# Hybrid encoder layer in split fp32: fold buffers split in place, loads in order of use, two splits moved, first up products by token halves

## The edit

The folded sum and difference are both written to `eo_raw`, a ring of two that holds the low parts afterwards; the difference no longer overwrites `xfold`, which is free once the sums are made. Loads of projection weights and fold blocks come ahead of the small constants, and those of `wo` later. The gain and the split of the Fourier weights (`wf`) are made in the loop; the pooling weights are split right after it; the turned blocks (`at`) are split ahead of the pooling sums. The two first up steps run the high weights on each token half, and the low weights once on both. GpSimd's two additions for a row's mean square become one VectorE operation. A dummy ScalarE operation comes first, and TensorE's first product of zeros is cut into six of 128 columns. Buffers of `wo`, `w13` and `w2` are placed anew.

```diff
+    eo_raw, eo_lo = in_place("eo", AT_EO, [P, EO, 2, D])      # EO = 2
+    (eo_hi,) = place(nc, AT_EO + 8 * K * EO, ("eo_hi", [P, 2, 2, D], F32R))
...
         def fold_load(j):
             if j >= XF:
-                sp.wait_ge(flo, 2 * (j - XF) + 2)
+                sp.wait_ge(fsum, 2 * (j - XF) + 2)
...
         fold_load(2)
+        w_load(3)
+        fold_load(3)
+        trig_load(2)
         sp.dma_start(wconv[:, :, :], t["w_conv"]).then_inc(conv_ld, 16)
...
+        w_load(4)
+        fold_load(4)
         sp.dma_start(dft[:, :, :], t["dft"]).then_inc(mixc_ld, 16)
         sp.dma_start(wf[:, :, :], t["w_fourier"]).then_inc(mixc_ld, 16)
-        w_load(3)
-        trig_load(2)
-        fold_load(3)
-        w_load(4)
-        fold_load(4)
         wf_load(0)
         w_load(5)
         fold_load(5)
         wf_load(1)
-        wo_load(0)
+        sp.dma_start(wp_raw[:, :, :], ...).then_inc(wp_ld, 16)
         w_load(6)
         fold_load(6)
+        wo_load(0)
         wo_load(1)
-        wo_load(2)
         w_load(7)
         fold_load(7)
...
     @block.scalar
+        nc.scalar.activation(first[:, :], x_ext[:, 0, D:D + 1], ACT.Square)
...
-            if i + 2 < NF:
-                fold_square(i + 2)
             if Z[i][0] == BZ:
                 conv_hi(Z[i][1])
...
+            if i + 2 < NF:
+                fold_square(i + 2)
+            if i in (5, 6):
+                wf_split(i - 5)
+        wp_split()
         w_split(10)
...
+        w_split(11)
         conv_hi(1)
-        for c in range(FC):
-            wf_split(c)
-        w_split(11)
         z_out(9)
-        for i in range(2):
+        for i in range(CT):
             wo_split(i)
...
     @block.vector
             if side == 0:
                 dve.wait_ge(frs, j + 1)
-                if j >= 1:
-                    dve.wait_ge(flo, 2 * (j - 1) + 1)
-            else:
-                dve.wait_ge(fsum, 2 * j + 1)
-            nc.vector.scalar_tensor_tensor(out=(fold_e[:, :], a)[side], in0=b, scalar=q_f[:, j:j + 1], in1=a,
+                if j >= EO:
+                    dve.wait_ge(dft_mm, j - EO + 1)
+            nc.vector.scalar_tensor_tensor(out=eo_raw[:, j % EO, side, :], in0=b, scalar=q_f[:, j:j + 1], in1=a,
...
+        def row_sum(ss, n, squares, summed):
+            dve.wait_ge(squared, squares + 2 * n + 2)
+            nc.vector.scalar_tensor_tensor(out=ss[:, n, 0:1], in0=ss[:, n, 0:1], scalar=eps[:, 0:1], in1=ss[:, n, 1:2],
+                                           op0=ALU.add, op1=ALU.add).then_inc(summed, 1)
...
             z_out(i + 1)
+            if i == 4:
+                for c in range(FC):
+                    wf_gain(c)
+            elif i in (6, 7):
+                wf_split(i - 6)
         w_split(10)
+        wp_split()
         conv_lo(1)
-        for c in range(FC):
-            wf_gain(c)
         w_split(11)
-        for c in range(FC):
-            wf_split(c)
-        pool_sums()
         for side in range(2):
             at_split(side)
+        pool_sums()
+        wo_split(0)
         z_out(10)
         pool_rest()
...
     @block.tensor
+        def up_high(f, n):
+            pe.wait_ge(w13l, f + 1)
+            for w in range(2):
+                out, hi, _ = up_parts(f, w)
+                for k in range(KT):
+                    if f == 0 and w == 0 and k % 4 == 0:
+                        pe.wait_ge(xfl, 2 * n + k // 4 + 1)
+                    nc.tensor.matmul(out[:, n, :, :]..., hi[:, k, :], xf[:, k, n, :, :]..., start=(n == 0 and k == 0), stop=False)
+        def up_low(f):
+            for w, done in enumerate((up1_mm, up3_mm)):
+                out, _, lo = up_parts(f, w)
+                for k in range(KT):
+                    ins = nc.tensor.matmul(out[:, :, 0, :], lo[:, k, :], xf[:, k, :, 0, :], start=False, stop=(k == KT - 1))
+                ins.then_inc(done, 1)
...
-        up(0, [0])
-        up(1, [0])
-        up(0, [1])
+        up_high(0, 0)
+        up_high(1, 0)
+        mid_turn(1)
+        up_high(0, 1)
+        up_low(0)
+        up_high(1, 1)
+        up_low(1)
```

More of the change, by code:

```diff
@@ L71 @@
 XF = 3
+EO = 2
 EDGE = 8
@@ L87 @@
 AT_FOLD = 40 * K
[L88 to L97, removed]
+AT_EO = 64 * K + 256
+AT_TRIG = 96 * K + 256
+AT_XT = 100 * K + 256
+AT_W = 119 * K + 256
+AT_WF = 143 * K + 256
+AT_EXT = 159 * K + 256
+AT_RAW = 171 * K + 512
+AT_C = 179 * K + 512
+AT_END = 190 * K + 512
 class Alloc:
@@ L134, in program @@
     (ident, wconv, pscale, power, half_eps, pw_f, q_f, ss_e, rs_e, ss_f, ss_n, rs_n, ss_o, rs_o, g_col, inv_w, edge,
-     mean, tab, mix_hi, mix_lo, junk, wp_hi) = place(
+     mean, tab, mix_hi, mix_lo, junk, wp_hi, first) = place(
         nc, AT_SMALL, ("ident", [P, P]), ("wconv", [P, CT, 3]), ("pscale", [P, CT]), ("power", [P, 4]),
@@ L140, in program, with in_place @@
         ("tab", [P, 4, 2, P]), *pair("mix", [P, FC, 2, P]), ("junk", [P, 2, D + 1], BF16),
-        ("wp_hi", [P, len(POOL_BLOCKS), P], F32R))
+        ("wp_hi", [P, len(POOL_BLOCKS), P], F32R), ("first", [P, 1]))
     minus_half, eps = half_eps[:, 0:2], half_eps[:, 2:4]
+    def in_place(name, start, shape):
+        return place(nc, start, (f"{name}_raw", shape)) + place(nc, start, (f"{name}_lo", shape, F32R))
     ys_hi, ys_lo = place(nc, AT_YS, *pair("ys", [P, KT, OWN]))
     (xfold,) = place(nc, AT_FOLD, ("xfold", [P, XF, 2, D + 1]))
-    (fold_e,) = place(nc, AT_FE, ("fold_e", [P, D]))
-    fh, fl = place(nc, AT_FH, *pair("fold", [P, 2, 2, D]))
+    eo_raw, eo_lo = in_place("eo", AT_EO, [P, EO, 2, D])
+    (eo_hi,) = place(nc, AT_EO + 8 * K * EO, ("eo_hi", [P, 2, 2, D], F32R))
     trig_hi, trig_lo = place(nc, AT_TRIG, *pair("trig", [P, 2, 2, P]))
     xT_hi, xT_lo = place(nc, AT_XT, *pair("xT", [P, KT, EXT]))
-    def in_place(name, start, shape):
-        return place(nc, start, (f"{name}_raw", shape)) + place(nc, start, (f"{name}_lo", shape, F32R))
     w_hi = [place(nc, AT_W + 8 * K * n, (f"w{n}_hi", [P, KT, P], F32R))[0] for n in range(ZR)]
@@ L164, in program @@
         ("X", [P, BW]), ("yc", [P, 2, OWN]))
-    zeros, ones, g_row = place(nc, AT_END, ("zeros", [P, 512]), ("ones", [1, P]), ("g_row", [1, D]))
-    wo_hi = [place(nc, AT_FOLD + 8 * K + 4 * K * n, (f"wo{n}_hi", [P, D], F32R))[0] for n in range(KT)]
+    zeros, ones, g_row = place(nc, AT_END, ("zeros", [P, P]), ("ones", [1, P]), ("g_row", [1, D]))
+    wo_hi = [place(nc, at, (f"wo{n}_hi", [P, D], F32R))[0] for n, at in enumerate(
+        (AT_EXT, AT_EXT + 4 * K, AT_EXT + 8 * K, AT_EO + 16 * K, AT_EO + 20 * K, AT_EO + 24 * K, AT_EO + 28 * K, AT_TRIG))]
     wo_raw, wo_lo = zip(*[in_place(f"wo{n}", at, [P, D]) for n, at in enumerate(
-        (AT_END, AT_END + 4 * K, AT_END + 8 * K, AT_EXT, AT_EXT + 4 * K, AT_EXT + 8 * K, AT_RAW, AT_RAW + 4 * K))])
+        (AT_END, AT_END + 4 * K, AT_END + 8 * K, AT_END + 12 * K, AT_EO - 8 * K, AT_EO - 4 * K, AT_RAW, AT_RAW + 4 * K))])
     win_a, win_b = place(nc, AT_FOLD, ("win_a", [P, CT, EXT]), ("win_b", [P, CT, EXT]))
     (xm,) = place(nc, AT_FOLD, ("xm", [P, 2, D]))
[L172 to L175, removed]
+    at_hi, at_lo = place(nc, AT_EO, *pair("at", [P, KT, 2, P]))
+    (ab_sb,) = place(nc, 48 * K, ("ab_sb", [P, 2, D]))
+    pr, pr_lo = in_place("pr", 48 * K, [P, CT, OWN])
+    (pr_hi,) = place(nc, 51 * K, ("pr_hi", [P, CT, OWN], F32R))
     fa, fb = place(nc, AT_XT, ("fa", [P, FC, 2, P]), ("fb", [P, FC, 2, P]))
@@ L178, in program @@
     (ab_hi,) = place(nc, AT_XT + 8 * K, ("ab_hi", [P, FC, 2, OWN], F32R))
-    w13_hi, w13_lo = zip(*[place(nc, at, *pair(f"w13_{s}", [P, 2, KT, P])) for s, at in enumerate((AT_W, 80 * K, AT_EXT))])
+    w13_hi, w13_lo = zip(*[place(nc, at, *pair(f"w13_{s}", [P, 2, KT, P])) for s, at in enumerate((AT_W, AT_EO, AT_EXT))])
     w13_raw = [place(nc, at, (f"w13_raw{s}", [P, 2, KT, P]))[0]
                for s, at in enumerate((AT_W + 16 * K, AT_WF, AT_WF + 8 * K, AT_END, AT_YS))]
-    w2_hi, w2_lo = zip(*[place(nc, at, *pair(f"w2_{s}", [P, D])) for s, at in enumerate((48 * K, 56 * K))])
+    w2_hi = [place(nc, at, (f"w2_{n}_hi", [P, D], F32R))[0] for n, at in enumerate((56 * K, AT_RAW + 4 * K))]
+    w2_lo = [place(nc, at, (f"w2_{n}_lo", [P, D], F32R))[0] for n, at in enumerate((60 * K, AT_END + 12 * K))]
     w2_raw = [place(nc, at, (f"w2_raw{s}", [P, D]))[0]
@@ L186, in program @@
     (g_ffn,) = place(nc, AT_C, ("g_ffn", [P, D]))
-    (xn,) = place(nc, 96 * K, ("xn", [P, 2, D]))
+    (xn,) = place(nc, 48 * K, ("xn", [P, 2, D]))
     (xf,) = place(nc, AT_XT, ("xf", [P, KT, 2, 2, P], F32R))
     g1, sil, g3, hf, h_hi, h_lo, g_fin = place(
-        nc, 64 * K, ("g1", [P, 2, OWN]), ("sil", [P, 2, OWN]), ("g3", [P, 2, OWN]), ("hf", [P, 2, OWN]),
+        nc, AT_EO + 16 * K, ("g1", [P, 2, OWN]), ("sil", [P, 2, OWN]), ("g3", [P, 2, OWN]), ("hf", [P, 2, OWN]),
         *pair("h", [P, 2, OWN]), ("g_fin", [P, D]))
@@ L216, in program @@
                                      "ys_h", "ys_l"))
-    o_mm, xm_done, nsum, nms, nrs, nnorm, ntr, xfh, xfl = (
```

(118 more changed lines are left out.)

10 lines of the change are left out of this document (3 added, 7 removed).

## What the kernel has to compute

```python
def reference(x, ...):                      # x (1, 2048, 1024) float32, one layer
    z = rmsnorm(x, g_mix) @ w_in            # 1024 -> 1792
    b_gate, c_gate, h, u_f, u_p = split(z)  # 384, 384, 384, 256, 384
    y_a = b_gate * conv3(c_gate * h)                       # over the tokens
    y_b = einsum(real(fft2(u_f, axes=(token, head_dim))), w_fourier)
    y_c = einsum(centred_mean(u_p, windows 2, 4, 8, 16) - u_p, w_pool) * pool_scale
    x = x + concat(y_a, y_b, y_c) @ w_out
    n = rmsnorm(x, g_ffn)
    x = x + (silu(n @ w1) * (n @ w3)) @ w2                 # 1024 -> 2816 -> 1024
    return rmsnorm(x, g_final)
```

## Where the time went without the edit

| | |
|---|---|
| time, median of 3 | 335.8 us |
| profiled execution | 335.84 us |
| span of its slowest core | 334.0 us |
| TensorE busy | 305.7 us (92%) |
| VectorE busy | 225.8 us (68%) |
| ScalarE busy | 183.8 us (55%) |
| share of TensorE in the chain that ended last | 62% |
| share of the load of xfold in that chain | 12% |
| share of VectorE in that chain | 11% |

### Its profile

The page is one execution under the profiler, slowest core; times in us unless marked ns, Lnnn a source line. Parts: engine busy times, 40 slices in busy tenths (PEclk is TensorE's granted clock), DMA queues, the critical chain, the costliest instruction groups (busy, mean ns, idle before and its releaser), DMA issues.

```text
span 334.0 us, 4256 instructions; the slowest of 8 cores (329.2 to 334.0 us)
## 1 busy us (share of the span) xinstructions
PE 305.7 (92%) x1663; PEld 261.4 (78%) x1663; DVE 225.8 (68%) x270; ACT 183.8 (55%) x272; POOL 20.0 (6%) x41
## 2 busy tenths in 40 slices
PE   7589888879958999999999999999999999999991
PEld 1488776758948877998888888888888888888880
DVE  1759789979599796566676666666666666666335
ACT  2679677685684851356665555555555555554322
POOL 1122112110000002100000000000000000000003
PEclk9999999998997999999999999999999999999998
DMA  6998789997204971253654555554455454510003
GB/s 167 271 318 241 240 268 325 320 348 245 88 0 102 352 293 74 120 197 115 261 192 188 190 188 188 191 188 188 190 188 188 190 189 188 190 63 0 2 0 127
DMA packets 15062, 61.59 MB, mean 184 GB/s; under 512 B 2193, under 2 KB 2577, under 8 KB 12226
## 3 DMA queue, kind: packets, MB, share of 16 engines
q1 hardware_dynamic: 15042, 61.32, 53.0%
HBM read 60.27 MB, written 1.05 MB: 184 GB/s over the span
## 4 chain that ended last, share of the span: by engine, by line
PE 62%; DMA 12%; DVE 11%; ACT 6%; issue 4%; POOL 2%; SPq 2%; DVEq 0%; POOLq 0%; ACTq 0%
PE ps L976 26%; PE ps L978 12%; DMA xfold<-in_x_fold 12%; PE ps L249 8%; PE ps L250 8%; PE ps L251 8%; DVE fold_lo L245 2%; DVE wo_lo L245 2%; ACT junk L440 2%; DVE fold_e L669 1%; ACT wo_hi L478 1%; ACT fold_hi L455 1%; DVE wfour_raw L690 1%; DVE wfour_lo L245 1%; PE ps L959 1%
## 5 line engine op out<-in xcount | busy, mean ns | idle before, releaser
L976 PE MATMUL ps<-xf,w_hi 128*128 128x512 f32 (+1 forms) x384 | 128.8, 387 | 0.0
L245 DVE TENSOR_TENSOR w_lo<-w_raw,w_hi 128x1024 fp32r<-128x1024 f32 (+1 forms) x56 | 92.0, 1642 | 43.7 <-ACT w_hi L544 29.8
L978 PE MATMUL ps<-xf,w_lo 128*128 128x256 f32 (+1 forms) x384 | 104.0, 271 | 0.0
L976 PEld LDWEIGHTS ps<-xf,w_hi 128*128 128x128 f32 x384 | 72.2, 188 | 14.7
L978 PEld LDWEIGHTS ps<-xf,w_lo 128*128 128x128 f32 x384 | 72.7, 189 | 0.8
L629 ACT ACTIVATE g<-ps 128x256 f32<-128x256 f32 x44 | 16.3, 375 | 50.2 <-PE ps L978 50.2
L536 ACT ACTIVATE w_hi<-w_raw 128x2048 fp32r<-128x2048 f32 x22 | 41.9, 1903 | 0.0
L249 PE MATMUL ps<-w_hi,h_hi 128*128 128x512 f32 x88 | 34.6, 393 | 0.0
L250 PE MATMUL ps<-w_lo,h_hi 128*128 128x512 f32 x88 | 34.5, 392 | 0.0
L251 PE MATMUL ps<-w_hi,h_lo 128*128 128x512 f32 x88 | 34.3, 389 | 0.0
L544 ACT ACTIVATE w_hi<-w_raw 128x1024 fp32r<-128x1024 f32 x22 | 23.3, 1059 | 16.8 <-PE ps L251 16.7
(11 more groups left out here) (129 smaller groups left out, 429.2 us busy)
## 6 DMA issues: line engine op xcount, KB each, us to landing
w_raw<-in_w SPq DMA_DIRECT2D x22, 1024.0 KB, 5.7
w_raw<-in_w SPq DMA_DIRECT2D x22, 512.0 KB, 3.4
xfold<-in_x_fold SPq DMA_DIRECT2D x8, 1024.0 KB, 9.2
w_raw<-in_wz SPq DMA_DIRECT2D x12, 512.0 KB, 10.1
wo_raw<-in_wo SPq DMA_DIRECT2D x8, 512.0 KB, 9.5
x_ext<-in_x_ext SPq DMA_DIRECT2D x2, 512.0 KB, 5.4
wfour_raw<-in_wfour SPq DMA_DIRECT2D x2, 512.0 KB, 8.4
xm<-in_x_own SPq DMA_DIRECT2D x1, 1024.0 KB, 8.2
```

What stands on the lines that cost most here:

```text
L245: return nc.vector.tensor_tensor(out, whole, hi.bitcast(F32), ALU.subtract)
L976: nc.tensor.matmul(out.rearrange("p n q t -> p (n q t)"), w13_hi[f % 3][:, w, k, :], xf[:, k, n, :, :].rearrange("p n q t -> p (n q t)"), ...
L978: ins = nc.tensor.matmul(out[:, :, 0, :], w13_lo[f % 3][:, w, k, :], xf[:, k, n, 0, :], start=False, stop=(k == KT - 1))
```

## On the chip

Change in run time: -1.4%.

| | before | after |
|---|---|---|
| time, median | 335.98 us | 331.64 us |
| ratio of the times, 95% interval | 1 | 0.9859 (0.9815 to 0.9902) |
| profiled execution, span of its slowest core | 334.0 us | 329.8 us |
| middle of the 8 cores' spans | 332.6 us | 327.0 us |

The kernel is 1.4% faster: 4.3 us. Executions in which the cores of one die show a low clock (one of the four after, at 347.37 us) are left out of every ratio and of the times of the experiments, and three experiments kept too few others for a ratio. A ratio weighs all executions that are left, so it can differ from the quotient of two medians by up to 0.2%.

What follows compares the result with a forecast made beforehand. TensorE, busy for 92% of the span, was taken to bound the kernel. Terms of 4.0, 1.5 and 2.0 us made 335.8 - 7.5 = 328.3 us, with a range of 323.5 to 332.8 us.

Steps and rivals of the forecast that it cites:

- Faster by over 1%: Outcome case for the whole kernel's time, given a chance of 0.79, against 0.17 for within 1% and 0.04 for slower.
- The turned blocks: Stretch behind the loop: the 4.6 us wait and low clock go, 6.3 us, less new waits of about 2.3 us; term 4.0 us.
- The loop: Transform loop: earlier fold buffer release and loads in order of use shorten transfer stalls, despite 4.7 us Fourier work; term 1.5 us.
- The up products: First two up products: 96 products instead of 128 save 3.7 us, less stalls of about 1.2 and 0.5 us; term 2.0 us.
- The tail: End of kernel: row sum moved to VectorE saves a GpSimd step but holds back the second residual; nothing.
- the early ScalarE operation: Early table load, said to end behind the second block's transfer; worth nothing.
- The strongest way to the other side: Fourier work in the loop delays later folds about 4.7 us, another idle piece brings 1.7 us low clock, other waits move: 338 us.

## Review

### Why the prediction was right in its direction and range, and its gain too large

The forecast was 328.3 us, 7.5 us less than before, with a range of 323.5 to 332.8 us. Measured were 331.64 us against 335.98 us, 4.3 us less, ratio 0.9859 (0.9815 to 0.9902). Faster by over 1% was the likeliest case and it came.

**The main cause of the gain** is two parts of the change. One is the earlier release of the fold buffers: with the fold loads waiting for the low parts again, and all else as after, the ratio to before is 0.9940 (0.9911 to 0.9968) and the loop of the middle core ends at 83.6 instead of 81.2 us, so the release is worth 0.81%, 2.7 us. The other is the up products by halves: with the pairs put back alone the ratio is 0.9933 (0.9905 to 0.9961), so they are worth 0.74% or 2.5 us, and 1.9 us by the stage itself. Each of the two differences is known to about 0.5%, and two comparisons that each stay on one chip give 2.5 and 2.0 us for them. The two sum to 1.55%, where the whole change has 1.41%, and a kernel with both undone took 335.23 us beside 335.49 us of before, in one pair of executions. So the rest of the change sums to about nothing, give or take half a per cent or more. It holds one part that costs 2.7 us, the order of the split and the sums, so the others in it give about as much back; which of them was not measured one by one.

**The turned blocks: 4.0 us forecast, 2.3 us measured on the slowest cores and 1.7 us on the middle one.** This is the step that failed: the wait of 4.6 us for the turned blocks and the 1.7 us of low clock behind it "should go: 6.3 us", less new waits of 2.3 us. On the slowest cores the way from the loop's end to the turned blocks' product is 5.2 us shorter (16.40 to 11.24 us), but 2.9 us come back before the output projection. TensorE waits 2.7 us for the pooled low parts, and behind that wait the granted clock is 0.74, 0.50 and 0.90 in three windows of 2 us, of its two levels mostly the 1.2 GHz one, again 1.7 us lost. New waits were priced, at nearly their size, but not what the clock does behind one; the low clock moved with the idle piece.

Why this wait is there was not seen in the forecast. It took the sums behind the split as part of the gain. In fact VectorE idles for 3.0 us ahead of the split, for ScalarE's high parts, while the sums' inputs are ready. With only these two swapped back the kernel took 327.72 us beside 335.12 us of before, ratio 0.9778 (0.9746 to 0.9810): the order in the change costs 2.7 us, most of the 3.2 us by which the gain was forecast too large. The wait for the pooled operand vanishes there, and the clock stays at 1.00 from 102 to 110 us. The 4.6 us wait of before had its cause in the Fourier work ahead of the sums, more than in the sums: with the sums first and the Fourier work in the loop, TensorE waits 0.9 us on the slowest core, and up to 2.4 us on another, and starts that product 12.7 us after the loop's end (80.5 to 93.2 us in the middle core); with the Fourier work behind the loop as well it is about 16.5 us, as before.

The Trainium skill, "TensorE: Matmul & The Clock Gate", section "HAM oscillation — how this bites in real kernels", warns that idle gaps of TensorE bring the half clock back. The traces agree on the slowest cores: the levels of 0.50 and 0.51 stand behind idle pieces of 2.7 and 4.6 us, and the slowest core of the kernel with the sums first shows none. The idle piece alone does not decide it, though: with the loads in the old order, three of eight cores had an idle piece of 2.9 us at that place and kept 1.00 from 86 to 114 us.

**The loop: 1.5 us forecast, 2.1 us measured on the middle core, and 0.2 us between the two slowest cores.** The two sides of the sum were there and both were larger than thought. With the Fourier work out of the loop it ends 3.7 us earlier, at 77.5 us in the middle core, so the other parts had shortened it by 5.8 us (83.3 to 77.5). Of these, 2.4 us are shown to be the release even with the Fourier work in (83.6 to 81.2 us); the rest was not found. The forecast gave the order of loads as one of its two reasons, and that is worth nothing that shows: 331.26 us and a loop end of 80.6 us with the old order, ratio 0.9866. So a term near the measured size is in part luck. The 0.2 us is one core of one execution, which ended its loop at 84.76 us where the eight lie between 80.3 and 84.8 us. It is no measure of the loop's worth in the time: the release alone, which works in the loop, is worth 2.7 us there. Over repeated executions on one chip the kernel with the old order of loads is 4.9 us shorter than before on the middle core and 4.5 us on the slowest, so the slowest core keeps nearly all of the gain.

**The up products: 2.0 us forecast, 1.9 us measured.** A pair of 256 and 128 columns took 0.231 us, and two products of 256 columns take 2 x 0.120 us. So 64 pairs, 14.8 us, became 96 products, 11.5 us: 3.3 us less, where 3.7 us was forecast. Of this 1.4 us is lost again, where the forecast had 1.7 us; 1.07 us of it is the stall at the second token half, for which it had 1.2 us. The result is near because both sides were a little too large. The weight loads of the pairs start every 0.11 to 0.12 us whatever the product has, so in the pairs a 128-column product costs nearly what one of 256 does. The Trainium skill, "TensorE: Matmul & The Clock Gate", section "LDWEIGHTS (loading the stationary operand)", gives a load of 128 weight columns as P / 1.2 ns, 107 ns. By that an estimate for the pair, two loads, is 0.213 us; the trace has 0.231 us and agrees within a tenth.

**The tail: nothing forecast, 0.39 us lost.** The sum of squares on VectorE stands between the two residuals, as was seen. The last squares end 0.86 us later behind the first of the last residuals than before, and from there to the last result the shorter GpSimd step gives back 0.47 us: 7.19 us in all, 6.80 us before. This is read from one core of each profile; neither this move nor the early ScalarE operation, also put at nothing, was run alone.

**The strongest way to the other side**, 338 us, was that the Fourier work delays every later fold by 4.7 us and that a second idle piece brings a second low clock. Both were real: the Fourier work costs the loop 3.7 us in the middle core, and behind the new idle piece 1.7 us went to the low clock. The first was outweighed by the release in the same loop, and the second took the place of the old low clock. Its 338 us does not follow from its own terms, as 335.8 + 4.7 + 1.7 is 342.2 us, or 340.2 us with the up products' 2.0 us taken off.

### What to carry to other kernels

When a wait goes away, look for what ends last next on the same engine, and price its wait with the low clock that can stand behind it. When two jobs of one in-order engine swap places, compare when the inputs of each are ready: the one that can start goes first, whatever is needed sooner, as long as it ends about when the other's input is there. Free a load's buffer at its last read, even if the copy that replaces it costs space. Judge a stage by all cores and by repeated runs: the slowest core of one pair of profiles showed 0.2 us in the loop, where the middle core had 2.1 us and a part undone alone 2.7 us in the time.

### What the runs showed of the hardware

The clock behind an idle piece is not the same on all cores. With the sums first, core 7 had TensorE idle for 1.9 us before the turned blocks' product and then shows 0.83, 0.50 and 0.82 in three windows of 2 us, while core 4 was idle for 2.4 us at the same place and stays at 1.00. Before, behind one and the same wait of 4.6 us, the clock missing from 86 to 114 us is 3.4 us on five cores and 1.7 us on three.

One transfer can hold the issuing queue for long: on the slowest cores, the 128 KB of `dft` took 1.14 us to issue before and 4.95 us after, where it stands at another place in the list:

```profile
19.24 1.14 SPq L335 DMA_DIRECT2D dft<-in_dft  x1
```

```profile
30.88 0.55 SPq L287 DMA_DIRECT2D xfold<-in_x_fold  x1
31.47 4.95 SPq L342 DMA_DIRECT2D dft<-in_dft  x1
36.46 1.13 SPq L343 DMA_DIRECT2D wf<-in_w_fourier  x1
```

The place alone does not do it: on the other seven cores of the same execution the issue took 0.59 to 2.51 us. On the slowest core it held back the next block of projection weights and all behind it. Why it took longer there was not tried.

The same loop on eight cores with the same instructions ends up to 4.9 us apart in one execution (80.12 to 84.99 us before). What decides which core is late was not settled; the spread is there with either order of the loads (4.9 us before, 4.5 us after).
